# First weight units of a transformer trunk brought in by quarters, with another order of TensorE's first stage

## What was changed

- Units 0 to 3 are no longer loaded whole. Each of four quarters holds the columns of two channel chunks of all four units (512 KB, in runs of 256 columns, 1 KB); quarter 0 takes the place of the four units, quarters 1 to 3 follow x of groups 1 to 3. ScalarE rounds a quarter in one instruction of 128x(4x256), VectorE lowers it in four of 128x256, and the first-stage matmuls wait for their own quarter.
- Of the decay window three tables are loaded (768 KB) in place of four; the fourth tap uses table 1 again.
- VectorE, ScalarE and TensorE run the first stage in another order: among others, chunk 1 ahead of the sums of group 1, the sums of group 2 ahead of chunk 2, the sums of group 3 ahead of chunk 4; `take_sums(3)` stands behind quarter 3 and unit 4 on VectorE, and `apply_x(6)` behind units 4 and 5 on ScalarE.

```diff
--- before.py
+++ after.py
@@ -305,7 +305,7 @@
 
 SEMAPHORES = (
 
-    "par_in", "first_cols", "first_used", "first_sums", "first_read", "first_turned", "scol_zeroed", "filter_in", "taps_in", "window_in", "dft0_in",
+    "par_in", "first_cols", "first_used", "first_sums", "first_read", "first_turned", "scol_zeroed", "first_hi", "first_lo", "filter_in", "taps_in", "window_in", "dft0_in",
     "gla_in", "dft_in", "odd_in", "ones_made", "fold_made", "rst_made", "silu_c",
 
     "hi_ready", "lo_ready", "w_used",
@@ -605,6 +605,12 @@
                     room = room.rearrange("p (h x) -> p h x", h=HALF if plan.units[n][0] == "o_q" else KVH)
                 sp.dma_start(room, unit_source(n)).then_inc(raw_in[n % RING], 16)
 
+            def load_quarter(g):
+
+                cols = slice(2 * g * P, 2 * (g + 1) * P)
+                sp.dma_start(raw[:, 0:4, cols].rearrange("p (j u) x -> p j u x", u=2),
+                             w1_d[0, 0, 0:2, :, :, cols].rearrange("j u p x -> p j u x")).then_inc(raw_in[g], 16)
+
             def load_to(n):
                 while pos[0] < min(n, NU):
                     load_unit(pos[0])
@@ -643,12 +649,14 @@
             for d in range(PAIRS):
                 load_first(d)
             load_x(0)
-            load_to(4)
-            sp.dma_start(window[:], window_d).then_inc(s["window_in"], 16)
+            load_quarter(0)
+            pos[0] = 4
+            sp.dma_start(window[:, 0:3, :], window_d[:, 0:3, :]).then_inc(s["window_in"], 16)
             for g in range(1, 4):
                 for d in range(PAIRS * g, PAIRS * (g + 1)):
                     load_first(d)
                 load_x(g)
+                load_quarter(g)
                 if g == 1:
                     sp.dma_start(dft0[:], dft_d).then_inc(s["dft0_in"], 16)
             load_to(RING - 1)
@@ -771,6 +779,17 @@
                     split_hi(pos[0])
                     pos[0] += 1
 
+            def quarter_hi(g):
+
+                cols = slice(2 * g * P, 2 * (g + 1) * P)
+                act.wait_ge(raw_in[g], 16)
+                ins = A.copy(w_hi[:, 0:4, cols], raw[:, 0:4, cols])
+                if g < 3:
+                    ins.then_inc(s["first_hi"], 1)
+                else:
+                    ins.then_inc(s["hi_ready"], 4)
+                    pos[0] = 4
+
             def apply_x(c):
 
                 act.wait_ge(x_in[c // 2], 16)
@@ -882,22 +901,33 @@
                     act.wait_ge(s["filter_h_read"], layer + 1)
                     act.wait_ge(s["ones_made"], 4)
                     A.activation(fh[0:FHID, layer, :], farg[:, layer, :], ACT.Sin).then_inc(s["filter_sin"], 1)
-                split_to(4)
+                quarter_hi(0)
                 apply_x(0)
                 apply_x(1)
                 for i in range(4):
                     act.wait_ge(s["taps_read"], i + 1)
                     A.activation(tsq[:, i, :], taps[:, i, :], ACT.Square).then_inc(s["taps_squared"], 1)
-                for g in range(1, 4):
-                    apply_x(2 * g)
-                    apply_x(2 * g + 1)
-                    if g == 3:
-                        split_to(RING - 1)
-                    for i in range(*((0, 1), (1, 2), (2, 4))[g - 1]):
-                        act.wait_ge(s["spectrum"], i + 1)
-                        if i == 0:
-                            A.copy(spec[:, 4, :], fbank(6)[:])
-                        A.copy(spec[:, i, :], fbank(6 + i)[:]).then_inc(s["spectrum_read"], 1)
+
+                def keep_spectrum(i):
+                    act.wait_ge(s["spectrum"], i + 1)
+                    if i == 0:
+                        A.copy(spec[:, 4, :], fbank(6)[:])
+                    A.copy(spec[:, i, :], fbank(6 + i)[:]).then_inc(s["spectrum_read"], 1)
+
+                quarter_hi(1)
+                apply_x(2)
+                apply_x(3)
+                keep_spectrum(0)
+                keep_spectrum(1)
+                quarter_hi(2)
+                apply_x(4)
+                apply_x(5)
+                keep_spectrum(2)
+                keep_spectrum(3)
+                quarter_hi(3)
+                split_to(RING - 1)
+                apply_x(6)
+                apply_x(7)
                 act.wait_ge(s["squares_added"], 3)
 
             def even_mixer():
@@ -1444,33 +1474,54 @@
                     link(V.scalar_tensor_tensor(rest, turns, -TWO_PI_MID, rest, ALU.mult, ALU.add))
                     V.tensor_scalar(farg[:, layer, :], rest, PI_LOW, -PI_LOW, ALU.min, ALU.max)\
                         .then_inc(s["filter_h_read"], 1)
+                def quarter_lo(g):
+
+                    cols = slice(2 * g * P, 2 * (g + 1) * P)
+                    dve.wait_ge(*((s["first_hi"], g + 1) if g < 3 else (s["hi_ready"], 4)))
+                    for u in range(4):
+                        if u >= 1:
+                            dve.wait_ge(*((s["first_lo"], 4 * g + u) if g < 3 else (s["lo_ready"], u)))
+                        V.tensor_tensor(lo_of(u)[:, cols], raw[:, u, cols], hi_of(u)[:, cols].bitcast(F32),
+                                        ALU.subtract).then_inc(s["first_lo" if g < 3 else "lo_ready"], 1)
+                    if g == 3:
+                        pos[0] = 4
+
+                def take_taps(i):
+                    dve.wait_ge(s["filter_taps"], i + 1)
+                    V.tensor_tensor(taps[:, i, :], fbank(2 + i)[:], window[:, (0, 1, 2, 1)[i], :], ALU.mult)\
+                        .then_inc(s["taps_read"], 1)
+
                 take_sums(0)
                 take_cols(0)
-                split_to(4)
+                quarter_lo(0)
+                dve.wait_ge(s["window_in"], 16)
+                take_taps(0)
                 lower(0)
+                take_taps(1)
                 lower(1)
-
-                def take_taps(i):
-                    dve.wait_ge(s["filter_taps"], i + 1)
-                    V.tensor_tensor(taps[:, i, :], fbank(2 + i)[:], window[:, i, :], ALU.mult)\
-                        .then_inc(s["taps_read"], 1)
-
-                dve.wait_ge(s["window_in"], 16)
-                for i in range(4):
-                    take_taps(i)
-                take_sums(1)
-                take_cols(1)
+                take_taps(2)
+                take_taps(3)
                 dve.wait_ge(s["taps_read"], 4)
                 for i, op in ((0, ALU.add), (1, ALU.add), (2, ALU.subtract), (3, ALU.subtract)):
                     V.tensor_tensor(tmix[:, i, :], taps[:, i % 2, :], taps[:, 2 + i % 2, :], op)\
                         .then_inc(s["taps_mixed"], 1)
-                for g in range(1, 4):
-                    lower(2 * g)
-                    lower(2 * g + 1)
-                    if g < 3:
-                        take_sums(g + 1)
-                        take_cols(g + 1)
+                quarter_lo(1)
+                take_sums(1)
+                take_cols(1)
+                lower(2)
+                lower(3)
+                take_sums(2)
+                take_cols(2)
+                quarter_lo(2)
+                lower(4)
+                lower(5)
+                quarter_lo(3)
+                split_to(5)
+                take_sums(3)
+                take_cols(3)
                 split_to(RING - 1)
+                lower(6)
+                lower(7)
 
             def filter_scale():
 
@@ -2030,11 +2081,10 @@
 
                 def first_chunk(k):
 
-                    if k == 0:
-                        for u in range(4):
-                            unit_split(n0 + u)
                     pe.wait_ge(s["ahi_ready"], k + 1)
                     for u in range(4):
+                        if k % 2 == 0:
+                            pe.wait_ge(*((s["first_lo"], 2 * k + u + 1) if k < KC - 2 else (s["lo_ready"], u + 1)))
                         for part in range(2):
                             pe.matmul(jbank(j0 + u)[:], w_tile(n0 + u, k)(part), a_hi[:, k, :],
                                       start=(k == part == 0), stop=False)
@@ -2045,6 +2095,7 @@
                 def last_chunks():
 
                     for u in range(4):
+                        unit_split(n0 + u)
                         for k in range(KC - 2, KC):
                             if u == 0:
                                 pe.wait_ge(s["a_ready"], k + 1)
@@ -2064,8 +2115,8 @@
                 def spectrum(i):
 
                     if i == 0:
-                        pe.wait_ge(s["taps_mixed"], 4)
                         pe.wait_ge(s["dft0_in"], 16)
+                    pe.wait_ge(s["taps_mixed"], 2 * (i // 2) + 2)
                     pe.wait_ge(*((s["taps_read"], i + 3) if i < 2 else (s["spectrum_read"], i - 1)))
                     for b in range(2):
                         ins = pe.matmul(fbank(6 + i)[:], dft0[:, b, i * P:(i + 1) * P], tmix[:, (i // 2) * 2 + b, :],
@@ -2089,16 +2140,28 @@
                 first_chunk(0)
                 tap(2)
                 tap(3)
-                for g in range(1, 4):
+                first_chunk(1)
+
```

(23 more changed lines are left out.)

## The computation

```python
def mod_input(z, mm, slot):
    return z * (1.0 + mm[:, 3 * slot + 1]) + mm[:, 3 * slot]

def swiglu(h, w1, w2):
    gate, up = jnp.split(h @ w1, 2, axis=-1)
    return (jax.nn.silu(gate) * up) @ w2

def hyena_filter_spectrum(length, w1, b1, fr1, w2, b2, fr2, w3, b3):
    ...
    h = jnp.sin(fr1.astype(f32) * (feats @ w1.astype(f32) + b1.astype(f32)))
    h = jnp.sin(fr2.astype(f32) * (h @ w2.astype(f32) + b2.astype(f32)))
    h = (h @ w3.astype(f32) + b3.astype(f32)).reshape(length, HYENA_FILTERS, 2, HYENA_WIDTH)
    ...
    h = h * jnp.exp(-t[:, :, None, None] * deltas)
    h_fwd, h_bwd = h[:, :, 0], h[:, :, 1]
    k = jnp.concatenate([h_fwd, jnp.zeros_like(h_fwd[:1]), jnp.flip(h_bwd[1:], axis=0)], axis=0)
    k = k * lax.rsqrt(jnp.sum(jnp.square(k), axis=0, keepdims=True) + 1e-6)
    return jnp.fft.rfft(k, axis=0)

    # in reference(), layer i, D_MODEL = 1024, 256 latent and 256 context tokens
    m = (sc @ ada_w[i] + ada_b[i]).reshape(Bn, N_MOD, 1, D_MODEL)
    h = ffn_sublayer(h, m, 0, ffn_w1[i, 0], ffn_w2[i, 0], ln_g[i, 0], ln_b[i, 0])
```

## Where the time went without the edit

| | us |
|---|---|
| median of 3 runs | 1732.29 (1732.1 to 1732.86) |
| the profiled execution, its own time | 1732.36 |
| its span in the profile | 1730.6 |
| TensorE busy | 1691.3 (98%) |
| VectorE busy | 1151.5 (67%) |
| ScalarE busy | 684.4 (40%) |
| granted TensorE clock, mean share of full speed | 0.99 |

### One profiled run, no edit

The page is one execution under the profiler, slowest core; times in us unless marked ns, Lnnn a source line. Parts: engine busy times, 40 slices in busy tenths (PEclk is TensorE's granted clock), DMA queues, the critical chain, the costliest instruction groups (busy, mean ns, idle before and its releaser), DMA issues. The chain is left out here.

```text
span 1730.6 us, 24344 instructions
## 1 busy us (share of the span) xinstructions
PE 1691.3 (98%) x9608; PEld 1440.0 (83%) x9608; DVE 1151.5 (67%) x1779; ACT 684.4 (40%) x1058; POOL 72.1 (4%) x60
## 2 busy tenths in 40 slices
PE   6999999999999999999999999999999999989997
PEld 4788888889888679888888889888888888889997
DVE  4377858887385768678733366778466687765556
ACT  4442233224363325532222237322232267664443
POOL 1000000001000001000000020000000110100001
PEclk9999999999999999999999999999999999989998
DMA  9555546632332011555332242554466342245653
GB/s 341 206 194 177 164 159 214 205 102 88 111 113 79 32 49 74 195 187 181 119 98 94 77 146 91 201 172 156 165 208 211 92 138 82 73 138 167 201 167 110
DMA packets 84839, 249.99 MB, mean 144 GB/s; under 512 B 8740, under 2 KB 22213, under 8 KB 84598
## 3 DMA queue, kind: packets, MB, share of 16 engines
q1 hardware_dynamic: 84056, 246.51, 43.2%
q0 software_dynamic: 448, 1.51, 0.3%
q10 hardware_dynamic: 222, 0.43, 0.1%
HBM read 247.36 MB, written 1.05 MB: 144 GB/s over the span
## 5 line engine op out<-in xcount | busy, mean ns | idle before, releaser
L1821 PE MATMUL bank<-a_hi,w_hi 128*128 128x512 f32 (+1 forms) x1528 | 557.0, 365 | 5.5 <-DVE yt L1645 2.8
L1822 PE MATMUL bank<-a_hi,w_lo 128*128 128x512 f32 (+1 forms) x1528 | 555.1, 363 | 0.0
L1823 PE MATMUL bank<-a_lo,w_hi 128*128 128x512 f32 (+1 forms) x1528 | 555.0, 363 | 0.0
L1124 DVE TENSOR_TENSOR w_lo<-raw,w_hi 128x1024 fp32r<-128x1024 f32 (+1 forms) x342 | 386.7, 1131 | 177.8 <-ACT w_hi L767 171.0
L767 ACT CAST w_hi<-raw 128x1024 fp32r<-128x1024 f32 (+1 forms) x342 | 324.6, 954 | 161.6 <-DMA raw<-in_dram 157.8
L1821 PEld LDWEIGHTS bank<-a_hi,w_hi 128*128 128x128 f32 x1528 | 289.2, 189 | 53.6 <-issue 5.3
L1823 PEld LDWEIGHTS bank<-a_lo,w_hi 128*128 128x128 f32 x1528 | 289.2, 189 | 45.1
L1822 PEld LDWEIGHTS bank<-a_hi,w_lo 128*128 128x128 f32 x1528 | 289.3, 189 | 44.6
L1142 DVE SCALAR_TENSOR_TENSOR acc<-ada,scol,acc 128x1024 f32<-128x1024 f32 x189 | 234.9, 1280 | 5.3 <-DMA ada<-in_dram 3.1
L1821 PE MATMUL bank<-h_hi,w_hi 128*128 128x512 f32 (+1 forms) x638 | 230.2, 361 | 0.0
L1823 PE MATMUL bank<-h_lo,w_hi 128*128 128x512 f32 (+1 forms) x638 | 229.6, 360 | 0.0
(11 more groups left out here) (291 smaller groups left out, 1791.2 us busy)
## 6 DMA issues: line engine op xcount, KB each, us to landing
raw<-in_dram SPq DMA_DIRECT2D x229, 512.0 KB, 3.6
ada<-in_dram SPq DMA_DIRECT2D x120, 512.0 KB, 3.8
raw<-in_dram SPq DMA_DIRECT2D x64, 384.0 KB, 3.1
raw<-in_dram SPq DMA_DIRECT2D x64, 320.0 KB, 2.9
first<-in_dram SPq DMA_DIRECT2D x32, 256.0 KB, 8.0
first<-in_dram SPq DMA_DIRECT2D x8, 512.0 KB, 6.4
hz<-in_dram SPq DMA_DIRECT2D x4, 512.0 KB, 7.8
window<-in_dram SPq DMA_DIRECT2D x1, 1024.0 KB, 11.0
```

What stands on the lines that cost most here:

```text
L1124: V.tensor_tensor(lo_of(n)[:, 0:cols], raw[:, n % RING, 0:cols], hi_of(n)[:, 0:cols].bitcast(F32), ALU.subtract).then_inc(s["lo_ready"], 1)
L1821: pe.matmul(dst, w_at(0), x_at(0), start=first, stop=False, skip_group_check=shared)
L1822: pe.matmul(dst, w_at(1), x_at(0), start=False, stop=False, skip_group_check=shared)
L1823: return pe.matmul(dst, w_at(0), x_at(1), start=False, stop=last, skip_group_check=shared)
```

## Timing with the edit

The edit hardly moved the run time (-0.34%).

| | before | after |
|---|---|---|
| median, us | 1732.1 (7 runs) | 1726.82 (7 runs, 1722.29 to 1727.76) |
| ratio to before | | 0.9966, 95% interval 0.9956 to 0.9976 (5.9 us, 4.2 to 7.6) |
| span of the profiled execution, us | 1730.6 | 1725.0 |
| TensorE busy, us | 1691.3 | 1688.2 |
| start of chunk 0 on TensorE, us | 21.19 | 17.69 |

The kernel is faster by 0.34% (the 5.9 us are from the ratio; the medians are 5.3 us apart), and the time lies inside the range. The first stage ends 6.7 us earlier, where 9.8 us were forecast.

A forecast was written before the change was run, and what follows sets the result against it. TensorE waits on a chain in the first 65 us and is 98% busy behind it. 9.8 us gained less 1.5 us: 1732.3 - 8.3 = 1724.0 us, 8 times in 10 between 1721.0 and 1728.5.

The forecast's parts named there:

- the earlier start: At the kernel's start: quarter 0 lands near 14.6 us, so chunk 0 starts near 17 us, 4 us earlier.
- the wait for the taps: TensorE's first-stage wait for the mixed taps (2.73 us, about 3 us more lost to slow clock) shrinks or goes.
- the shorter queue: Loads at 360 GB/s: 1.84 MB fewer ahead of group 1, which lands about 5 us earlier, near 22 us.
- the last link: End of first stage: chain from quarter 3, landed 43.5 us, starts unit 0's last chunk near 53.3, against 63.12.
- The 1.5 us taken off: Deducted from the 9.8 us: TensorE idles some 3 us before chunk 5 and the last chunks; clock may fall again.

## Afterwards

### Why the prediction was nearly right, and which step was wrong

**Forecast and measured.** The forecast was 1724.0 us, 8.3 us below before: 9.8 us gained in the first stage, less 1.5 us for idling. Measured were 1726.82 us, 5.9 us below before by the ratio, and a first stage that ended 6.7 us earlier (its last chunk started at 56.44 us in place of 63.12).

**The main cause of the gain: TensorE starts earlier and then hardly stops.** In the first stage, two parts of the change each give about two thirds of what both give. With the new order alone, and the four units loaded whole, the stage ended 4.1 us earlier (time 3.3 us lower). With the quarters alone, in the old order, it ended 4.4 us earlier (time 5.2 us lower). Together it ended 6.7 us earlier.

The quarters start chunk 0 at 17.69 us in place of 21.19, since four 128x256 subtractions (1.80 us) stand in front of it and not four of 128x1024 (5.22 us). The order lets VectorE make the mixed taps of the filter ahead of the columns of group 1 (from 25.47 us on, before from 32.70), and gives TensorE chunk 1 ahead of the sums of group 1, and spectrum 1 and the sums of group 2 while the columns travel over VectorE and ScalarE. TensorE's wait for the mixed taps falls from 2.73 to 0.33 us, and the slow stretch behind it (granted clock 0.66 and 0.64), which had cost some 3.0 us, is gone.

The two parts sum to 8.5 us and not to 6.7. In the run with the quarters alone the slow stretch happened to be shorter and cost 1.6 us, which makes up 1.3 of the 1.8 us; the rest is within the scatter of the start of chunk 0 (16.7 to 17.7 us in the kernels with the quarters). This was only worked out, not tested.

**Right: the earlier start, and the wait for the taps.** Chunk 0 was forecast 4 us earlier and came 3.5 us earlier; in other executions of kernels with the quarters it started at 16.7 to 17.1 us, so 3.5 is the low end. The clock did not fall again in the first stage.

**Too large, and without effect: the shorter queue.** Three quarters and a table fewer ahead of group 1 were to bring it 5 us earlier, near 22 us, by a rate of 360 GB/s. It landed at 23.2 us, 3.8 us earlier (27.0 before): in the kernel before, the last three of the four units had landed within 3.9 us, faster than that rate, and quarter 0 landed 0.7 us later than unit 0 had. Group 3 landed at 42.7 us, where 40 was forecast and 43.1 had been measured before; why it gained so little is not shown. In the stage this changed nothing up to the sums of group 1: TensorE reached them at 27.38 us, no earlier than before (27.29), because it now has chunk 1 in front of them, so the data of group 1 waited, not TensorE. The table alone was tested: with all four tables loaded the last chunk started at 56.58 us, not 56.44, and the time was 1725.97 us, so these 256 KB were worth nothing that can be seen.

The columns of group 1 were made at 32.5 us in both kernels. On VectorE the four subtractions and additions of the mixed taps took 4.58 us in place of 2.49, and the lowering of quarter 1 (1.79 us) stands between them and the copy of the sums.

**Right in form, started too early: the last link.** The forecast let the last chunk start behind a chain: quarter 3 lands (43.5 us, or near 43 where the forecast reckons the queue) and is rounded and lowered, unit 4 is lowered, the sums of group 3 are copied, turned and made into columns, ScalarE makes x in four steps, and VectorE lowers it; this gave 53.3 us. The chain is there, and TensorE's last wait (0.94 us for `a_lo`) is for its end:

```profile
47.42 1.80 DVE L1484 TENSOR_TENSOR w_lo<-raw,w_hi 128x256 fp32r<-128x256 f32 x4 [2.28 <-ACT w_hi L786]
49.33 1.23 DVE L1154 TENSOR_TENSOR w_lo<-raw,w_hi 128x1024 fp32r<-128x1024 f32 x1
50.47 0.28 DVE L1443 COPY sums<-bank 128x128 f32<-128x128 f32 x1
51.24 0.23 DVE L1451 TENSOR_TENSOR acol<-bank,mods 128x4 f32<-128x4 f32 x2 [0.48 <-PE bank L1927]
```

From the start of rounding (46.34) to the last chunk (56.44) it took 10.1 us, where 9.8 were forecast. The step that failed is its start. Quarter 3 landed at 45.5 us, 2.0 us later than forecast, and ScalarE rounded it only 0.8 us after that, at 46.34, because it stood in line behind the copy of a spectrum that TensorE had to finish first. The 2.0, 0.8 and 0.3 us are the 3.1 us by which the forecast was too good at the last chunk (53.3 against 56.44).

**Left out: TensorE's own work.** Even a quarter 3 at 43.5 us would not have brought 53.3. From the starts of its rows in the changed kernel: chunk 0 and two taps 6.4 us, chunk 1 3.2, three groups of sums 6.9, four spectra with their waits and the turn of group 1 8.0 (1.8 to 2.0 us each), chunks 2 to 5 with their turns 11.7, three matmuls of the last chunks 0.9, and the waits of 0.55 and 0.94 us: 38.7 us from 17.69 to 56.44. Most of it is work in line; its waits for other engines are 0.33, 0.40, 0.55 and 0.94 us. Without the last two the last chunk would have started near 55 us, and with the forecast's chunk 0 at 17 us still near 54.3 (estimates from this sum). The prediction never added this up.

The run that took quarter 3 out of the chain bears it out. With the columns of group 3 made ahead of quarter 3 on VectorE and turned ahead of chunk 4, the stage from the sums of group 1 to the last chunk took 27.4 us in place of 29.1 and the last two waits were gone, with TensorE in line up to the last chunks. That kernel took 1722.33 us, which is more than these 1.7 us below the changed kernel; the two profiled executions also differ in their start (1.35 us) and in a slow stretch near 492 us (1.7 us).

**Luck in the number.** The 1.5 us taken off were meant for 3 us of idling and a clock that might fall again. TensorE waited 1.5 us before the last chunks, and the clock did not fall in this stage. So this term covered half of the 3.1 us that the chain was off, and not for its own reason.

**What was given back later.** In the profiled executions 6.7 us at the first stage became 5.6 us at the end. A stretch of low granted clock (0.67 over 5.2 us) at 492 us cost 1.7 us in the changed kernel, while the one of the kernel before (0.83 over 10 us, near 475 us) lay ahead of a point where TensorE waits for VectorE anyway, and cost nothing. All four variants of the changed kernel that were profiled had the wait of 2.0 us at this point and a granted clock of 1.00 behind it; the one with four tables had a span of 1723.0 us in place of 1725.0. So nothing in the change demands this loss. Whether other executions of the changed kernel had it is not shown.

### What to carry to other kernels

When waits in front of the bounding engine are taken away, add up that engine's own work between the new start and the end of the stage before following any chain of another engine: the later of the two sets the end. A chain can also start late because an engine in it stands in line behind something that waits for the bounding engine. Here a wait of the matmul engine of 2.73 us cost 3.0 us more in one execution and 1.6 us more in another, by the slow clock behind it, so filling it with other work in line (4.1 us) was worth about as much as the earlier start (4.4 us). Read a loss of clock far behind the change in several executions before it is put down to the change.

### What the runs showed of the hardware

**VectorE and GpSimd.** The four tmix operations read two tensors in SBUF. In the kernel before they ran after GpSimd had done its additions of the squared taps, and took 2.49 us; in the changed kernel the two overlap:

```profile
25.32 2.98 POOL L722 TENSOR_TENSOR tsq<-tsq 128x512 f32<-128x512 f32 x2 [2.61 <-ACT tsq L909]
...
25.47 4.58 DVE L1506 TENSOR_TENSOR tmix<-taps 128x512 f32<-128x512 f32 x4
```

The last two of the four, behind GpSimd's end, took 0.68 us each again, as before, and the four took 4.58 to 4.60 us in all three other kernels with the new order, while the old order with the quarters had 2.49. The Trainium skill, SBUF — State Buffer, section "Who interferes with whom", says that a VectorE instruction with two inputs in SBUF contends with a GpSimd instruction that reads SBUF; the trace agrees, with 2.1 us.

**TensorE at the start.** The matmuls of chunk 0 start 0.43 us apart, and from 21.9 us on they start 0.23 us apart (the four of the row at 21.89 take 0.94 us), while the table gives a granted clock of 1.00 over both stretches:

```profile
18.91 0.63 PE L2089 MATMUL bank<-a_hi,w_lo 128*128 128x512 f32 x1
19.33 0.63 PE L2089 MATMUL bank<-a_hi,w_hi 128*128 128x512 f32 x1
...
21.89 1.09 PE L2093 MATMUL bank<-a_lo,w_hi 128*128 128x512 f32 x4
22.83 1.88 PE L2111 MATMUL bank<-fw,fh 65*128 65x512 f32 x4
```
```profile
17.60:21.80 4.20, 4.20 (x10) 2.98 (x9) 3.05 (x6) 3.74 (x8) 0.38 (x1) 1.00 1.11 354
21.90:24.00 2.10, 2.10 (x8) 1.34 (x7) 0.11 (x1) 0.00 (x0) 0.81 (x1) 1.00 1.06 377
```

In the kernel before, the same matmuls have the same distance of 0.43 us in a stretch where the granted clock is 0.50:

```profile
39.25 0.63 PE L2039 MATMUL bank<-a_hi,w_lo 128*128 128x512 f32 x1
39.68 0.63 PE L2039 MATMUL bank<-a_hi,w_hi 128*128 128x512 f32 x1
```
```profile
39.20:40.90 1.70, 1.70 (x5) 1.32 (x4) 0.00 (x0) 0.94 (x2) 0.00 (x0) 0.50 1.10 348
```

So the record of the clock misses the slow start, and the distance between matmuls is the surer reading. The Trainium skill, TensorE: Matmul & The Clock Gate, section "Seeing it yourself", warns that the clock's events in a trace can be unreliable; this trace agrees, with 1.00 shown beside a distance of 0.43 us. After the wait of 2.73 us the granted clock fell in both kernels that had it. After a wait of 2.0 us at one and the same instruction it fell in one execution and not in four others, each of another kernel.
